# A transformer block with 32 experts: b_down's products on four row groups, first transfers in smaller pieces, the first gather in two parts

**Profiler page.** One profiled execution on the slowest core, in us unless ns is written; L12 is line 12 of the kernel. 1 busy time (PEld: TensorE's weight loads), 2 busy tenths in 40 slices (PEclk: granted clock), 3 DMA queues, 4 the chain that ended last, 5 costly groups with the idle time before them and its releaser, 6 DMA issues.

```text
span 1148.1 us, 13553 instructions
## 1 busy us (share of the span) xinstructions
PE 1063.7 (93%) x5354; PEld 474.9 (41%) x5354; DVE 356.7 (31%) x608; ACT 203.7 (18%) x312; POOL 21.7 (2%) x34
## 2 busy tenths in 40 slices
PE   7999998999999999999999999999999999999877
PEld 6998973333333333333333333333333333333333
DVE  5548655133322222222222222222223332220313
ACT  4346522011111111111111011101111111111124
POOL 1230000000000000000000000000000000000000
PEclk9999999899999999999999999999999999999989
DMA  8675699899999999999999999999999999999920
GB/s 319 235 305 183 261 403 373 351 427 428 428 429 429 428 429 428 428 429 429 428 429 429 428 429 429 428 429 428 388 423 429 429 429 429 428 428 426 426 92 37
DMA packets 37848, 440.92 MB, mean 384 GB/s; under 512 B 4352, under 2 KB 7296, under 8 KB 8640
## 3 DMA queue, kind: packets, MB, share of 16 engines
q1 hardware_dynamic: 37248, 438.86, 91.2%
q10 hardware_dynamic: 576, 1.72, 0.4%
HBM read 437.95 MB, written 2.62 MB: 384 GB/s over the span
## 4 chain that ended last, share of the span: by engine, by line
PE 50%; DMA 45%; DVE 3%; ACT 1%; issue 1%; SPq 0%; DVEq 0%; ACTq 0%
PE ps L656 47%; DMA ring<-in_w_down 40%; DMA ring<-in_w_gate_up 4%; PE ps L896 1%; DMA ring<-in_w_o_pool 1%; DVE ring_split L1015 1%; PE ps L853 1%; ACT ring_split L460 0%; DMA ring<-in_w_in 0%; PE ps L785 0%; PE ps L860 0%; DVE acc L1233 0%; PE ps L752 0%; DVE ring L1028 0%; DVE ring L1052 0%
## 5 line engine op out<-in xcount | busy, mean ns | idle before, releaser
L656 PE MATMUL ps<-ring,xg 128*64 128x512 f32 x2048 | 450.4, 597 | 5.3 <-DMA ring<-in_w_gate_up 4.4
L656 PE MATMUL ps<-ring,mid 128*64 128x512 f32 (+1 forms) x1088 | 262.2, 602 | 46.8 <-DMA ring<-in_w_down 45.5
L656 PEld LDWEIGHTS ps<-ring,xg 128*64 128x64 f32 x2048 | 144.4, 138 | 307.4 <-issue 297.5
L1203 DVE TENSOR_TENSOR xg<-ps,consts 128x512 f32<-128x512 f32 x32 | 22.1, 691 | 653.7 <-PE ps L853 653.7
L656 PEld LDWEIGHTS ps<-ring,mid 128*64 128x64 f32 (+1 forms) x1088 | 82.1, 141 | 204.1 <-issue 135.5
L566 ACT ACTIVATE gu_sb<-ps 128x1024 f32<-128x1024 f32 x32 | 32.8, 1024 | 456.0 <-PE ps L656 456.0
L1233 DVE TENSOR_TENSOR acc<-acc,ps 128x1024 f32<-128x1024 f32 x66 | 77.3, 1212 | 11.1 <-PE ps L656 11.1
L656 PE MATMUL ps<-acc_split,ring_split 128*128 128x256 f32 x384 | 70.3, 284 | 2.1 <-DVE ring L1028 2.1
L576 ACT ACTIVATE y_sb<-ps 128x512 f32<-128x512 f32 x32 | 19.1, 598 | 258.5 <-PE ps L656 258.5
L656 PE MATMUL ps<-y_sb,sel 64*128 64x512 f32 x256 | 63.6, 615 | 0.7 <-ACT y_sb L576 0.7
L656 PE MATMUL ps<-hfn,pick 128*64 128x512 f32 x256 | 61.8, 604 | 0.8 <-DVE pick L1190 0.8
(11 more groups left out here) (166 smaller groups left out, 591.4 us busy)
## 6 DMA issues: line engine op xcount, KB each, us to landing
ring<-in_w_gate_up SPq DMA_DIRECT2D x120, 2048.0 KB, 24.8
ring<-in_w_down SPq DMA_DIRECT2D x62, 2048.0 KB, 25.5
ring<-in_w_gate_up SPq DMA_DIRECT2D x16, 1024.0 KB, 9.6
ring<-in_w_in SPq DMA_DIRECT2D x15, 1024.0 KB, 5.3
ring<-in_w_out SPq DMA_DIRECT2D x4, 1024.0 KB, 4.8
ring<-in_w_down SPq DMA_DIRECT2D x4, 1024.0 KB, 11.5
ring<-in_w_ple_gate SPq DMA_DIRECT2D x2, 2048.0 KB, 39.5
ring<-in_w_o_pool SPq DMA_DIRECT2D x2, 1024.0 KB, 8.2
```

What stands on the lines that cost most here:

```text
L656: return pe.matmul(o, l, r, start=start, stop=stop, **kw)
L1203: tt(xg[:, h, :, :].rearrange("p (a c) s -> p a c s", a=2), bank(6).rearrange("p (c a s) -> p a c s", c=4, a=2), consts[:, C_FFN:C_FFN + K ...
```

**Timings so far.**

| | before |
|---|---|
| median of 3 runs (lowest, highest) | 1147.7 us (1146.64, 1149.09) |
| the profiled execution: its time, its span | 1149.83 us, 1148.1 us |
| TensorE matmul busy | 1063.7 us, 93% |
| VectorE, ScalarE busy | 356.7 us, 203.7 us |
| chain that ended last | TensorE 50%, DMA 45%, VectorE 3%, ScalarE 1% |
| moved by DMA | 440.92 MB, mean 384 GB/s |
| mean granted TensorE clock | 0.988 |

**Task.**

```python
h = rms_norm(x, norm_mix_g)                 # x: 256 x 1024
q, k, v, u, g = split(h @ w_in, ...)        # w_in: 1024 x 4096
...
x = x + merged @ w_out
hf = rms_norm(x, norm_ffn_g)
logits = hf @ router_w + router_b           # 256 x 32
top_vals, top_idx = top_k(logits, 4); gates = softmax(top_vals)
for each expert e, for the rows xb of hf that chose it (weight wt):
    gu = xb @ w_gate_up[e] + b_gate_up[e]   # 1024 x 2048
    hid = (clip(gu[:, 1::2], -7, 7) + 1) * (glu * sigmoid(1.702 * glu))   # glu = min(gu[:, 0::2], 7)
    y = hid @ w_down[e] + b_down[e]         # 1024 x 1024
    x[rows of xb] += y * wt
x = x + sigmoid(rms_norm(x, norm_ple_g) @ w_ple_gate) * (p @ w_ple_proj)
return rms_norm(x, norm_final_g)
```

**Change tried.** It has three parts. b_down comes as a 128x512 array (its two column halves, then both again) in one transfer, and its four products use rows 32i to 32i+31 of weights and data, for bank 4 + i; the gates are turned into four row groups by four products with the identity. The first transfers of x and of w_in's unit 0 are cut into chunks 0-1, 2-3 and 4-7, where they were cut into 0-3 and 4-7. The rank and pick of block 0 are made before the choice of block 1, block 0's rows are normed before the last squares of block 1, and the part of expert 0's gather that reads block 0 stands before the last rank product.

```diff
-        gate_rows = row256[0:E, :]
+        gate_rows = row256[:, 0:P]
-        bd_half = (y_sb[0:E, :], hid[0:E, :])
@@ SyncE
-            half = BLOCK * KD // 2
-            for i in range(2):
-                sp.dma_start(x_raw[:, 4 * i:4 * i + 4, :], x_t[4 * i * P:4 * (i + 1) * P, :]
+            for i, (c, n) in enumerate(((0, 2), (2, 2), (4, 4))):
+                sp.dma_start(x_raw[:, c:c + n, :], x_t[c * P:(c + n) * P, :]
                              .rearrange("(c p) t -> p c t", p=P)).then_inc(s_xt[i], 16)
-                sp.dma_start(ring[:, 0, i * half:(i + 1) * half], w_in[BLOCKS[0], :, i * half:(i + 1) * half]
-                             ).then_inc(s_win[0] if i else s_first, 16)
+                sp.dma_start(ring[:, 0, c * BLOCK:(c + n) * BLOCK], w_in[BLOCKS[0], :, c * BLOCK:(c + n) * BLOCK]
+                             ).then_inc(s_win[0] if i == 2 else s_first[i], 16)
...
-            for half in range(2):
-                sp.dma_start(bd_half[half], b_down[:, half * BANK:(half + 1) * BANK]).then_inc(s_bd, 16)
+            sp.dma_start(y_sb[:, :], b_down).then_inc(s_bd, 16)
@@ ScalarE
             for n in range(2):
                 for b in range(TB):
                     act.wait_ge(x1_ready, 2 * n + b + 1)
+                    if n and b:
+                        act.wait_ge(wout_done, 4)
+                        normed(0)
...
-            act.wait_ge(wout_done, 4)
-            normed(0)
             normed(1)
...
-            act.activation(gate_rows, bank(5)[0:E, 0:T], ACT.Copy).then_inc(gate_rows_ready, 1)
+            act.activation(gate_rows, bank(5)[:, 0:P], ACT.Copy).then_inc(gate_rows_ready, 1)
@@ TensorE
-            mm(bank(2)[:, 0:E], tri, chosen[:, 0, :], True, True)
+            mm(bank(2)[:, 0:E], tri, chosen[:, 0, :], True, True).then_inc(early_rank, 1)
...
             logits(1)
+            pe.wait_ge(early_pick, 1)
+            pe.wait_ge(norm_ready, 1)
+            pe.wait_ge(turned_out, 4)
+            for half in range(2):
+                mm(bank(6)[SLOTS * half:SLOTS * (half + 1), :], pick[:, 0, 0, :], hfn[:, 0, half * BANK:(half + 1) * BANK],
+                   True, False)
             pe.wait_ge(chosen_ready, 2)
             mm(bank(2)[:, E:2 * E], tri, chosen[:, 1, :], False, True).then_inc(rank_done, 1)
...
             pe.wait_ge(norm_ready, 2)
-            gather(0, 0, 0)
+            pe.wait_ge(pick_ready, 1)
+            for half in range(2):
+                last = mm(bank(6)[SLOTS * half:SLOTS * (half + 1), :], pick[:, 0, 1, :],
+                          hfn[:, 1, half * BANK:(half + 1) * BANK], False, True)
+            last.then_inc(gath_done, 1)
...
-            for b in range(TB):
-                last = pe.transpose(bank(5)[0:E, b * P:(b + 1) * P], gates[:, b, :], ident[:, :])
+            for i in range(4):
+                last = mm(bank(5)[E * i:E * (i + 1), 0:P], gates[:, i // 2, :], ident[:, :], True, True)
...
-            pe.wait_ge(s_bd, 32)
+            pe.wait_ge(s_bd, 16)
             pe.wait_ge(xg_ready, 2)
-            for b in range(TB):
-                for half in range(2):
-                    last = mm(bank(4 + 2 * b + half), gate_rows[:, b * P:(b + 1) * P], bd_half[half], True, True)
-                last.then_inc(scat_done, 1)
+            for i in range(4):
+                g = slice(E * i, E * (i + 1))
+                last = mm(bank(4 + i), gate_rows[g, :], y_sb[g, :], True, True)
+                if i % 2:
+                    last.then_inc(scat_done, 1)
@@ VectorE
+            def make_rank(b):
+                chain(stt(out=rank1[:, b, :], in0=bank(2)[:, b * E:(b + 1) * E], scalar=1.0, in1=chosen[:, b, :],
+                          op0=ALU.add, op1=ALU.mult))
+
+            def first_pick(b, ready):
+                tt(pick[:, 0, b, :], iota1[:, 0:SLOTS], rank1[:, b, 0:1].to_broadcast([P, SLOTS]),
+                   ALU.is_equal).then_inc(ready, 1)
...
                 make_rstd(b, b)
+                if b:
+                    dve.wait_ge(chosen_ready, 1)
+                    dve.wait_ge(early_rank, 1)
+                    make_rank(0)
+                    first_pick(0, early_pick)
                 choose(b)
             dve.wait_ge(chosen_ready, 2)
             dve.wait_ge(rank_done, 1)
-            chain(stt(out=rank1[:, :, :], in0=bank(2)[:, 0:TB * E].rearrange("p (b e) -> p b e", b=TB), scalar=1.0,
-                      in1=chosen[:, :, :], op0=ALU.add, op1=ALU.mult))
+            make_rank(1)
+            first_pick(1, pick_ready)
...
-                dve.wait_ge(scat_done, 2)
                 tt(hid, l_act, sg, ALU.mult).then_inc(hid_ready, 1)
...
-            make_pick(0, 0, 0, 0)
@@ host
-        "b_down": f("b_down", E, D), ...
+        "b_down": np.tile(f("b_down", E, 2, BANK).transpose(1, 0, 2).reshape(2 * E, BANK), (2, 1)), ...
```

More of the change, by code:

```diff
@@ L173, in bank @@
             return ps[:, b * BANK:(b + n) * BANK]
-        s_xt = [sem(f"xt_landed{i}") for i in range(2)]
+        s_xt = [sem(f"xt_landed{i}") for i in range(3)]
+        x_piece = (0, 0, 1, 1, 2, 2, 2, 2)
         s_norms, s_pack, s_pw, s_x, s_relb, s_rb, s_bd = (sem(n) for n in (
@@ L178, in block_kernel @@
         s_bias_out, s_bias_in = sem("bias_rows_stored"), sem("bias_landed")
-        s_first = sem("first_half_unit_landed")
+        s_first = [sem(f"first_unit_piece_landed{i}") for i in range(2)]
         s_win = [sem(f"w_in_landed{i}") for i in range(RAW)]
@@ L223, in block_kernel @@
         counts_read, lists_ready = sem("counts_read"), sem("lists_ready")
+        early_pick, early_rank = sem("first_pick_block0_ready"), sem("rank_block0_done")
         pick_ready, gath_done, xg_ready = sem("pick_ready"), sem("gather_done"), sem("xg_ready")
@@ L440, in _ @@
             for c in range(0, KD, 2):
-                act.wait_ge(s_xt[c // 4], 16)
+                act.wait_ge(s_xt[x_piece[c]], 16)
                 act.activation(h_t[:, c, :], x_raw[:, c, :], ACT.Copy,
@@ L664, in _ @@
             for k in range(KD):
-                if k % 4 == 0:
-                    pe.wait_ge(s_xt[k // 4], 16)
-                    pe.wait_ge(s_win[0] if k else s_first, 16)
+                if k in (0, 2, 4):
+                    pe.wait_ge(s_win[0] if k == 4 else s_first[k // 2], 16)
                 pe.wait_ge(h_ready[k % 2], k // 2 + 1)
@@ L1002, in _ @@
             for c in range(1, KD, 2):
-                dve.wait_ge(s_xt[c // 4], 16)
+                dve.wait_ge(s_xt[x_piece[c]], 16)
                 ts(h_t[:, c, :], x_raw[:, c, :], consts[:, C_MIX + c:C_MIX + c + 1], None,
@@ L1362 @@
         "router_b": f("router_b", E), "w_gate_up": units("w_gate_up", E, chunks=GU_ROW), "w_down": units("w_down", E, chunks=2 * DN_ROW),
-        "b_down": f("b_down", E, D), "w_ple_gate": units("w_ple_gate", chunks=4), "w_ple_proj": f("w_ple_proj", PLE, D),
+        "b_down": np.tile(f("b_down", E, 2, BANK).transpose(1, 0, 2).reshape(2 * E, BANK), (2, 1)), "w_ple_gate": units("w_ple_gate", chunks=4), "w_ple_proj": f("w_ple_proj", PLE, D),
         "norm_final_g": f("norm_final_g", D),
```

**Forecast.** Weight loads bound the kernel from about 150 us, so only closing two holes in them saves time. From 1147.7 us, 1.6 + 4.4 - 0.3 + 0.2 = 5.9 us off gives 1141.8 us, range 1139.3 to 1144.8.

**Effect.** Run time stayed within half a per cent, down by 0.39%.

| | before | after |
|---|---|---|
| median (lowest, highest) of 20 executions each | 1149.28 us (1146.64, 1153.3) | 1144.8 us (1141.77, 1148.65) |
| ratio, 95% interval | | 0.9961 (0.9952 to 0.997) |
| the profiled execution: its time, its span | 1149.83 us, 1148.1 us | 1145.32 us, 1143.5 us |

The change makes the kernel 4.5 us faster (0.39%), between 3.4 and 5.5 us by the interval. The prediction had 5.9 us. The forecast time was 1141.8 us, so 1144.8 us is 3.0 us above it and on the upper end of its range: 1.4 us because the gain is smaller, and 1.6 us because the kernel before took 1149.28 us in these 20 executions and not the 1147.7 us of the three that the forecast started from.

What follows compares the result with a forecast made beforehand.

Steps and rivals of the forecast that it cites:

- the second hole: Weight loads at 205 to 210 us wait for expert 1's first products; DMA share 0.12, all 4.4 us regained.
- the larger load: b_down's doubled load, 128 KB at 429 GB/s, costs 0.3 us.
- predicted: 3.1 and 2.5: Before expert 1's release: b_down's products on four row groups save 3.1 us; expert 1's first row, clock up, some 2.5 us.
- The low pace: First 6 us of expert 1 run at the lower clock: 12 instructions in 5 us, against 0.21 us each later.
- 1.6 us of the first hole: Load wait at 180 to 185 us, 2.35 us lost; the early gather starts expert 0 1.6 us earlier, regaining as much.
- The smaller pieces: Smaller first transfers start TensorE earlier, but the sum of squares needs all of x; 0.2 us gained.
- The rival: First transfers land 2 us later, norm and pick delay routing 1 us, products do not overlap: 1150.5 us; slower 0.03.

**Why the prediction was right in its direction and its gain 1.4 us too large.**

**What bounds the kernel.** The prediction said that weight loads bound it from 150 us on and that time comes only from two holes in them, stretches in which the loads wait for TensorE to free a place: one near 182 us, ended by expert 0's first products, which free the place for expert 2's first load, and one near 207 us, ended by expert 1's. That held up to the last gate and up load, in the traces of all eight kernels timed (before, the whole change, six variants): it lands 849.3 to 849.9 us after expert 2's first load is issued, plus the second hole where there is one. In the whole change it landed 4.66 us earlier and the span was 4.6 us shorter. What stands behind that load, 107.9 to 110.4 us, varied with TensorE's clock near 1090 us, and the prediction had no term for it.

**The main cause: b_down's products and the second hole.** The prediction gave this 4.4 us, less 0.3 us for the larger load. It is the main cause of the measured gain: with b_down's part alone the kernel took 1145.5 us against 1149.6, ratio 0.9963 (0.9951 to 0.9976), beside 0.9961 for the whole change. The predicted terms were good too: the products went from 4.14 to 1.07 us, and expert 1's first products ran at the full clock. From expert 2's first load to the one that ends the second hole it was 25.08 us before, 19.21 us in the change, and 21.74 us in an execution with the serial products at the full clock: 2.5 us of the 5.87 went with the length of the products, 3.3 us with the clock (predicted: 3.1 and 2.5). The low pace that the prediction read as 12 instructions in 5 us comes from a window that still holds two of b_down's products; the pace itself is right (0.41 us each in the low stretch of the whole change). The Trainium skill ("TensorE: Matmul & The Clock Gate", Measured speedup vs the span model) has 3.07 times for four products on 32 rows each, packed; here, with both at the full clock, it was 3.60 us against 1.07, 3.4 times, somewhat more than the page has. The size of the hole was read as 4.4 us from the 5 us window in which the DMA share was 0.12. In that execution it was worth more, because the loads also start slowly behind a hole (229 GB/s from 210 to 212 us in place of 429): the last gate and up load landed 855.0 us after expert 2's first load was issued, where it is 849.6 us without the hole, so the hole cost 5.4 us. Over many executions it is likely less, since the clock need not fall: in one of the three traces with serial products it stayed up, and the hole was 1.7 us. So the agreement of the predicted 4.1 us with the 4.1 us between the medians is in part luck. How the gain over many executions divides between the length of the products and the clock stays open: with the products on four row groups made four times over, the ratio rose from 0.9961 to 0.9989, some 3 us, of which the profiled execution shows 1.6 us.

**The step that failed: 1.6 us of the first hole.** The prediction said that expert 0's products start 1.6 us earlier, and that the first hole shrinks by as much. The start did move: from 12.88 to 10.74 us after the first load behind w_out's end is issued (180.53 - 167.65, 179.45 - 168.71), 2.1 us. But the step took the granted clock of before as fixed, without saying so. Before, the low stretch (1.2 GHz) lay from 171 to 178 us, over the idle time of the routing and the gather, and ended before expert 0's products. In the profiled execution of the change it began at 177 us and lay until nearly 184 us over expert 0's first products, which took 0.83 us a pair in place of 0.43. The load that they free came as long after w_out's end as before: 16.59 against 16.58 us. With the same gather but the first transfers as before, the stretch lay from 171 to 178 us again, and the load came after 15.23 us, 1.35 of the predicted 1.6 us earlier. When, besides, products that nobody reads kept TensorE busy through the routing, the clock stayed up, the same load came after 13.98 us, and the hole nearly closed. So the low clock over the released products is what took the gain, in the executions profiled. Why the stretch fell there is open: of the four traces with the early gather and no added products it fell over expert 0's first products in two, in none of the three without the early gather. In the times the early gather is not worthless: alone it made the kernel 2.5 us (1.0 to 4.0) faster, yet added to b_down's part it took the ratio only from 0.9963 to 0.9961, which the intervals can't tell from nothing or from 1.6 us. What it is worth over many executions stays open.

**The smaller pieces.** The prediction counted 0.2 us of gain, since the sum of squares needs all of x. It did not count that six issues put the last piece of x behind one more pair: it was issued at 2.75 us instead of 1.81, and landed at 10.8 to 10.9 us in both traces that have the smaller pieces, against 9.65 to 10.08 us in the six that have not. All that follows started about 1.1 us later in the whole change, whose chain of waits goes through that piece. In the times neither a gain nor a cost of the smaller pieces can be seen: with them alone the kernel took 0.9997 of its time (0.9986 to 1.0007), and with the whole change 0.9961, with or without them. A cost of more than 0.8 us lies outside the first interval.

**The sum.** Predicted 1.6 + 4.4 - 0.3 + 0.2 = 5.9 us; measured 4.5 us. In the profiled executions: 5.4 us from the second hole, nothing from the first, 1.07 us given back because expert 2's first load came later, 4.3 us in all of the 4.66; the rest is within the 0.6 us by which the time from that load to the last one varies without a hole. So the step that missed is the 1.6 us of the first hole, and the 0.2 us of gain from the pieces was a loss of about 1.1 us in this execution. The forecast time missed by 3.0 us and not by 1.4, because it started from 1147.7 us, the median of three executions, where twenty gave 1149.28; that it still ends on the upper end of the range, 1144.8 us, is luck. The rival, in which late pieces, a late routing and products that don't overlap make it slower, had its first element right (1.1 us, not 2) and the other two wrong: the products overlapped, and the inserted norm and pick moved the choice of block 1 by nothing that the path shows.

**What to carry to other kernels.**

Where loads run at their full rate, look for the holes in them and for the release that ends each; an engine's time is worth something only up to the size of the hole behind it. A stretch of low TensorE clock has to be read as a part of the schedule: with the same gather it lay over idle time in two traces and over the products that matter in two, so check the granted clock over the released products, not only when they start. Pack products of 32 rows onto the four row groups where they stand ahead of a release. Take the time to start from out of many executions, since the median of three was 1.6 us off here. And when a first transfer is cut smaller, look at when its last piece lands.

**What the runs showed of the hardware.**

- The clock fell while TensorE was busy without a gap: before, from 201 to 209 us, with PE busy 8.00 of 8.00 us, behind b_down's serial products on 32 rows.

```profile
201.00:209.00 8.00, 8.00 (x20) 2.12 (x20) 3.53 (x5) 0.00 (x0) 0.00 (x0) 0.57 0.57 246
209.00:215.00 6.00, 6.00 (x30) 1.97 (x28) 0.00 (x0) 0.00 (x0) 0.00 (x0) 1.00 0.81 292
```

  It did so in two of the three traces with serial products and in none of the five with products on all four row groups, of which one made them four times over. The cause of the fall is not shown. The Trainium skill ("TensorE: Matmul & The Clock Gate", What's actually happening) says that the gate goes by how busy the engine has been recently, and that where a change falls varies from run to run; the first fits the added products, with which there was no low stretch in the routing (granted clock 1.00 from 168 to 178 us), and not plainly the fall from 201 us over a busy TensorE. The second agrees: in seven executions of the change without the pieces the mean granted clock was 0.986 to 0.991, in twenty of the whole change 0.986 to 0.994. The stretch of the routing began between 171 and 177 us and lasted about 7 us in six traces, 10 us in one.
- Behind a hole the loads start slowly. Before, from 210 us on, and then at their full rate:

```profile
210.00:212.00 2.00, 2.00 (x12) 0.66 (x10) 0.00 (x0) 0.00 (x0) 0.00 (x0) 1.00 0.89 229
212.00:215.00 3.00, 3.00 (x16) 0.98 (x14) 0.00 (x0) 0.00 (x0) 0.00 (x0) 1.00 1.00 426
```

- The spread of the times goes in part with the clock. Of the 20 executions of the whole change the four with a mean granted clock of 0.994 took 1141.8 to 1142.8 us, the three with 0.986 took 1146.89 to 1147.07 us. But the six with 0.989 took 1143.7 to 1148.65 us, so the mean clock alone does not give the time. The kernel's own spread, 6.9 us, is more than what any of the three parts is worth.
